# Sliding-window attention: the probabilities' transposes moved ahead of the query's and key's transposes in TensorE's step

### What does this kernel compute?

```python
def sliding_window_attention(h, positions, w_in, q_gain, k_gain, sinks, w_out):
    ...                                     # w = 128, dh = 64, 16 query heads on 4 key heads
    q = rope(rmsnorm(q.reshape(b, s, SWA_HEADS, dh), q_gain), positions)
    k = rope(rmsnorm(k.reshape(b, s, SWA_KV_HEADS, dh), k_gain), positions)
    ...                                     # keys: previous and current block of 128
    scores = jnp.einsum("bnqkgd,bnskd->bnkgqs", qb, kb).astype(jnp.float32) * (dh ** -0.5)
    scores = jnp.where(mask, scores, -jnp.inf)
    ...                                     # a sink column per head
    probs = jax.nn.softmax(jnp.concatenate([scores, sink], axis=-1), axis=-1)[..., :-1]
    o = jnp.einsum("bnkgqs,bnskd->bnqkgd", probs.astype(vb.dtype), vb)
    return o.reshape(b, s, SWA_HEADS * dh) @ w_out
```

### Which lines change?

In TensorE's list of a step, d (block s-2) stands ahead of b (block s-1). No other engine's list changes. The first two steps have a list of their own, and so has the drain; both stay. Thirty steps are left in which the order is turned.

```diff
@@ in step(), the list of TensorE @@
                     a_pe(eng, g, s)
                     if begins and s == 3:
                         norm_stat_pe(eng, 2, 1)
+                    run(d_pe, g, s, 2)
                     run(b_pe, g, s, 1)
-                    run(d_pe, g, s, 2)
                     if not turn:
                         run(lambda *a: f_pe(*a, 0), g, s, FLAG)
                     run(c_pe, g, s, 1)
```

### What does the profiler show before the change?

One profiled execution on the slowest core, in us unless ns is written; L12 is line 12 of the kernel. 1 busy time (PEld: TensorE's weight loads), 2 busy tenths in 40 slices (PEclk: granted clock), 3 DMA queues, 4 the chain that ended last, 5 costly groups with the idle time before them and its releaser, 6 DMA issues. The chain is left out here.

```text
span 2542.3 us, 35354 instructions
## 1 busy us (share of the span) xinstructions
PE 2480.3 (98%) x11593; PEld 2075.6 (82%) x11593; DVE 1798.5 (71%) x3095; ACT 1011.4 (40%) x1816; POOL 341.7 (13%) x667
## 2 busy tenths in 40 slices
PE   8999999999999999999999988999999999999999
PEld 6888888878778888888888877888877888888887
DVE  6545444454478877777877778888888777687775
ACT  6222322232323444443333345555565444423332
POOL 2102011021000300000000055444431000000000
PEclk9999999999999999999999999999999999999999
DMA  6112022120170334438444111011014344554413
GB/s 205 38 50 75 13 59 66 50 79 10 50 273 34 125 108 165 165 124 317 146 164 151 45 37 27 17 42 36 24 61 139 138 143 173 215 215 166 166 34 100
DMA packets 195069, 269.80 MB, mean 106 GB/s; under 512 B 22225, under 2 KB 104433, under 8 KB 194930
## 3 DMA queue, kind: packets, MB, share of 16 engines
q1 hardware_dynamic: 192626, 263.85, 30.3%
q10 hardware_dynamic: 2304, 4.20, 0.4%
HBM read 190.41 MB, written 77.60 MB: 105 GB/s over the span
## 5 line engine op out<-in xcount | busy, mean ns | idle before, releaser
L533 PE MATMUL ps<-bh,uw_hi 128*128 128x512 f32 x880 | 343.4, 390 | 4.9 <-DVE uw_lo L875 2.3
L535 PE MATMUL ps<-bh,uw_lo 128*128 128x512 f32 x880 | 342.8, 390 | 0.0
L534 PE MATMUL ps<-bl,uw_hi 128*128 128x512 f32 x880 | 342.8, 390 | 0.0
L533 PE MATMUL ps<-opB_hi,opA_hi 128*128 128x512 f32 x784 | 305.0, 389 | 0.0
L534 PE MATMUL ps<-opB_lo,opA_hi 128*128 128x512 f32 x784 | 305.0, 389 | 0.0
L535 PE MATMUL ps<-opB_hi,opA_lo 128*128 128x512 f32 x784 | 305.0, 389 | 0.0
L720 DVE TENSOR_TENSOR xT<-ps,xT 128x512 f32<-128x512 f32 x256 | 172.8, 686 | 80.3 <-PE ps L535 75.8
L533 PE MATMUL ps<-aT_hi,wd_hi 128*128 128x512 f32 x504 | 200.7, 398 | 4.7 <-DVE xT L720 4.7
L533 PEld LDWEIGHTS ps<-bh,uw_hi 128*128 128x128 f32 x880 | 165.6, 188 | 40.3 <-issue 6.3
L1452 DVE TENSOR_TENSOR xT<-ps,xT 128x512 f32<-128x512 f32 x196 | 131.5, 685 | 94.1 <-PE ps L535 94.1
L534 PE MATMUL ps<-aT_lo,wd_hi 128*128 128x512 f32 x504 | 196.8, 391 | 0.0
(11 more groups left out here) (333 smaller groups left out, 5653.8 us busy)
## 6 DMA issues: line engine op xcount, KB each, us to landing
blkB<-t_dram SPq DMA_DIRECT2D x42, 1024.0 KB, 5.5
raw<-in_w_up SPq DMA_DIRECT2D x64, 512.0 KB, 4.7
raw<-in_ret_w_in SPq DMA_DIRECT2D x48, 512.0 KB, 4.9
blkA<-in_w_down SPq DMA_DIRECT2D x24, 1024.0 KB, 7.6
t_dram<-xn SPq DMA_DIRECT2D x72, 256.0 KB, 2.0
xT<-x_dram SPq DMA_DIRECT2D x24, 512.0 KB, 6.8
t_dram<-h SPq DMA_DIRECT2D x48, 256.0 KB, 2.1
y_dram<-xn SPq DMA_DIRECT2D x32, 256.0 KB, 2.3
```

The lines of the kernel that those rows point to most:

```text
L533: pe.matmul(bank, ah, bh, start=(begin and i == 0), stop=False, skip_group_check=not begin)
L534: pe.matmul(bank, ah, bl, start=False, stop=False, skip_group_check=not begin)
L535: last = pe.matmul(bank, al, bh, start=False, stop=(i == len(pairs) - 1), skip_group_check=not begin)
```

### How long did it take before?

| | |
|---|---|
| median of 3 runs | 2542.68 us (2542.17 to 2542.9) |
| profiled execution, its own time | 2544.05 us |
| its span, first to last instruction | 2542.3 us |
| TensorE busy | 2480.3 us (98%) |
| VectorE busy | 1798.5 us (71%) |
| ScalarE busy | 1011.4 us (40%) |
| GpSimd busy | 341.7 us (13%) |
| granted TensorE clock, mean | 0.995 |

### What happened to the run time?

Run time went up by 1.4%.

The kernel after the change takes 2578.96 us (median of 3 runs, 2578.79 to 2578.99) against 2542.68 us: 1.4% slower, ratio 1.014, 95% interval 1.0126 to 1.0155. The profiled execution spans 2577.0 us; the mean granted clock is 0.997 (0.995 before).

The account below looks back on a forecast made before the run. The prediction took a closed loop through TensorE, ScalarE and VectorE to bound a regular step: 3.55 + 8.88 = 12.43 us against 11.01. Allowing 1.25 us over 30 steps, about 38 us, it forecast 2580 us, range 2562 to 2592.

Parts of the forecast that it names:

- closed a loop: Attention stage: reciprocal, probabilities' scaling and transposes, query's transposes, high parts, VectorE's chain, next reciprocal; 12.43 us against 11.01 us.
- 3.55 us from the reciprocal to the query's low part: Regular attention step: from the reciprocal's start at 1649.15 to VectorE's query low part, put at 1652.70 after the swap.
- The second term: VectorE's chain in a regular step, from the query's low part to the next reciprocal: 8.88 us, from the old timeline.
- The allowance for irregular steps: Attention's irregular steps: existing waits may hide part of the 1.4 us, so 1.25 us a step, about 38 us.
- The rival that didn't come: Attention stage: slack in VectorE's chain absorbs the 1.4 us and the loop does not close; no slower, 2541 us; same 0.04.

### Why was the prediction right?

Forecast were 2580 us (range 2562 to 2592), measured 2578.96 us.

**The main cause.** The change made the kernel 36.3 us (1.4%) slower because it closed a loop. The query's and key's transposes now stand behind the probabilities' transposes on TensorE, and these hang on the softmax of the block before; that softmax ends VectorE's chain, and the chain begins with the query's and key's parts. A regular step became as long as this loop, 12.32 us, where it had been as long as TensorE's own list, 11.02 us (the profile lists no wait of TensorE in the regular step that starts at 1649.15 us). All of it lies in the attention: with cuts at the stage's end it took 415 us instead of 379, what follows took 647 instead of 648.

**The two delays add, and each was measured.** Ahead of the query's transposes the change puts a wait for the scaled probabilities (0.56 us) and eight transposes (0.82 us). With the wait alone put there the kernel took 2554.05 us, 11 us more than the kernel before beside it. With the wait and four of the eight transposes ahead it took 2565.62 us, 22 us more. With all eight it takes 2578.96 us. A regular step took 11.52, 11.88 and 12.32 us: 0.50 us for the wait, 0.80 for the transposes. The last two kernels have the same 0.56 us of waiting for the probabilities in a regular step and the same TensorE work, and differ by 13 us: what counts is when the query's transposes come out.

**TensorE's second wait.** In the stage its wait for the key's low part grew from 6.4 us to 14.4 us (7.9 with four transposes ahead), as the probabilities' transposes no longer stand between the key's transposes and the scores. No run removed this wait alone. Two readings speak against it as the limit: VectorE's mask, which reads the scores, waited for them for 0.6 us in the whole stage, and with the variance moved on VectorE (next paragraph) the wait stayed at 15.0 us while the kernel became 16.6 us faster.

**The loop runs through VectorE.** Moving 0.8 us of variance work on VectorE out of the chain into its idle time, after the change, brought the time from 2578.96 to 2562.37 us without touching TensorE. The same move in the kernel before gave 2540.08 us against 2543.21, and its regular steps stayed at 11.02 us. So VectorE's place in the loop sets the time of a regular step only in the new order.

**The sum, term by term.** The prediction took 3.55 us from the reciprocal to the query's low part and 8.88 us from there to the next reciprocal, 12.43 us. Measured were 3.43 and 8.89 us, 12.32 us. The second term was a piece of the old timeline that the change doesn't touch, and it held to 0.01 us. The first was built from three pieces: reciprocal to the probabilities' transposes 1.18 us, as forecast; these transposes 0.82 us until the next load instead of 0.86; query's transposes to the low part 1.43 us instead of 1.51. So the regular step grew by 1.30 us instead of 1.42: 0.56 us of wait and 0.82 of transposes, less the 0.08 us by which the low part came sooner.

**The long steps.** At the end of a group VectorE also splits the next group's weights, and a step takes 15.45 us. VectorE's lines (DVE) in such a step of the kernel before:

```profile
1671.20 0.18 DVE L2398 RECIPROCAL rden<-den 128x4 f32<-128x4 f32 x1
...
1673.33 0.42 DVE L2350 TENSOR_TENSOR qT_lo<-ps,qT_hi 128x256 fp32r<-128x256 f32 x1
...
1686.65 0.18 DVE L2398 RECIPROCAL rden<-den 128x4 f32<-128x4 f32 x1
```

The kernel after:

```profile
1685.34 0.18 DVE L2398 RECIPROCAL rden<-den 128x4 f32<-128x4 f32 x1
...
1688.78 0.42 DVE L2350 TENSOR_TENSOR qT_lo<-ps,qT_hi 128x256 fp32r<-128x256 f32 x1 [1.32 <-ACT kT_hi L2318]
...
1702.09 0.18 DVE L2398 RECIPROCAL rden<-den 128x4 f32<-128x4 f32 x1
```

Before, the profile shows no wait of VectorE in this step: its own list set it. After, the step is the loop again: 3.44 us instead of 2.13 from the reciprocal to the query's low part, and 13.31 instead of 13.32 from there on. That is why these steps grow by 1.3 us too, and why moving the variance gave them 0.59 us after the change (16.75 to 16.16) and only 0.05 before it (15.45 to 15.40).

**The allowance for irregular steps was partly right, and partly luck.** The forecast took 1.25 us over 30 steps, 38 us, since existing waits might hide some; this size was a guess. The three long steps hid nothing (15.45 to 16.75 us). Of the others near the groups' starts one stayed at 13.5 us (13.49 and 13.47), one went only from 12.72 to 12.83, and three grew by 0.8 to 0.9 us, while the first grew by 1.95. That gives 36 us instead of 30 x 1.3 = 39, 3 us hidden. Existing waits can account for them: before, TensorE waited in such steps for the rotated key from GpSimd (7.1 us in the stage, of which one wait of 3.3 us lies in the drain), and after the change 0.4 us of this is left besides the drain's 3.8 us. No run tests this. The guess took off 5 us (30 x 1.42 less 38), and 2 of them made good for a part of the 3.6 us by which the regular step was set too long. Without the allowance the sum would have given 2585 us. The mechanism doesn't rest on this luck; that the forecast came within 1 us does.

**The rival that didn't come.** The other outcome of the forecast was no slowdown, 2541 us: slack on VectorE would have had to absorb the delay. VectorE was busy for 75.65 us of 90 in the kernel before, which looks like slack, but a part of that idle time lies inside the loop: it waits for the high part of the output, which stands behind the exponentials on ScalarE, before the next reciprocal (0.36 us a step), and the idle time for the key's high part is time in which nothing later in its list may start. Nor did earlier transposes of the probabilities help: ScalarE and VectorE take the query and key first, so TensorE's wait for the probabilities' low parts was 3.6 us before and 4.2 us after.

**What busy shares say here.** The stretch from 1600 to 1690 us, with busy us of TensorE's matmuls, its weight loads, VectorE, ScalarE and GpSimd; the kernel before, then the kernel after:

```profile
1600.00:1690.00 90.00, 87.15 (x516) 79.60 (x514) 75.65 (x183) 51.50 (x158) 40.83 (x127) 1.00 0.11 30
```

```profile
1600.00:1690.00 90.00, 81.25 (x470) 70.93 (x469) 66.97 (x167) 46.65 (x144) 38.44 (x120) 1.00 0.06 17
```

The Trainium skill, page "Perfetto Trace Analysis", section "Identifying the Most-Contended Engine", advises to find the engine with the highest occupancy, TensorE being judged by its weight loads and not by its matmuls, and to optimize it first. For the kernel before, the trace agrees: the loads were busy for 79.60 of 90 us, more than any other engine, and TensorE's own list set the step. After the change the loads are still the busiest, 70.93 us against VectorE's 66.97, but the measurement decides otherwise: 17 us were gained by reordering VectorE, with TensorE's list untouched. The Trainium skill's same page, "Perfetto Trace Analysis", section "Optimization Strategy", also advises to look at the gaps of the engine and at the semaphore that ends them, and to make that dependency start sooner. That reading fits: the gap before the probabilities' transposes (0.56 us in the regular step shown) leads back through ScalarE to VectorE's reciprocal.

**Left open.** Why the wait alone costs 0.5 us a regular step in the two middle groups and 0.4 us in the first and last, and why the first interval grew by 1.95 us, was not tried.

### What carries over to other kernels?

In a software-pipelined step, ask for each swap on an in-order engine whether the operation moved back starts a chain that ends in the operation moved ahead. If so, the step can't be shorter than the loop; lay it out from the old timeline, replace only the piece that the swap changes, and compare its length with the busy engine's own list. The work that a swap puts ahead of a chain's head counts in full, though no engine has more to do.

### What did the runs show that was not expected?

The waits that the profile lists for TensorE's matmuls don't price the loss alone. In the attention all of them together grew by 27 us (28.8 us from 1510 to 1890 us before, 55.4 us from 1510 to 1930 us after), while the stage grew by 36 us. The other 9 us stand as busy time: 359.10 us against 349.89 us for the same 2018 matmuls. With the weight loads it is the other way: the stage less their busy time is 64 us before (379 - 315.02) and 104 us after (415 - 311.49), 40 us more, and at the probabilities' transposes of a regular step the same stall reads 0.88 us on the loads and 0.56 us on the matmuls. Idle and busy time have to be read together.
